# Routing scratch out of the weight ring, and a new order of the expert weight loads, in a hybrid attention and MoE step

**Trace summary.** How to read it: one execution, slowest core, us unless ns; L and a number is a source line. 1 busy time by engine, 2 the same in 40 slices (tenths; PEclk the granted TensorE clock), 3 DMA queues, 4 the chain that set the end, 5 groups by cost and what they waited for, 6 DMA issues and landing times. The chain is left out here.

```text
span 1295.6 us, 22102 instructions
## 1 busy us (share of the span) xinstructions
PE 1132.0 (87%) x8219; PEld 788.4 (61%) x8220; DVE 547.1 (42%) x1081; ACT 472.9 (36%) x913; POOL 271.6 (21%) x392
## 2 busy tenths in 40 slices
PE   5999999999878999998789699963899998689926
PEld 4999999999835666666466488842333332223302
DVE  4442114303455777777353445447223322223317
ACT  4421122122135666766443422210544442334412
POOL 1001121110021344577000111110122211111103
PEclk9999999999958999999887899985899998789978
DMA  5302222220050000000655622128598899998547
GB/s 188 121 30 75 74 75 88 92 79 27 1 195 10 9 10 10 9 9 10 208 212 172 195 82 99 44 85 338 206 338 312 323 397 364 340 379 352 221 155 288
DMA packets 72993, 201.51 MB, mean 156 GB/s; under 512 B 11033, under 2 KB 31769, under 8 KB 64720
## 3 DMA queue, kind: packets, MB, share of 16 engines
q1 hardware_dynamic: 61056, 169.64, 36.0%
q0 software_dynamic: 11856, 30.75, 6.5%
HBM read 176.11 MB, written 32.37 MB: 161 GB/s over the span
## 5 line engine op out<-in xcount | busy, mean ns | idle before, releaser
L565 PE MATMUL psP<-w_hi,xn_hi 128*128 128x256 f32 (+1 forms) x864 | 249.0, 288 | 3.0 <-DVE xn_lo L449 2.0
L565 PE MATMUL psP<-w_lo,xn_hi 128*128 128x256 f32 (+1 forms) x864 | 243.5, 282 | 0.0
L565 PE MATMUL psP<-w_hi,xn_lo 128*128 128x256 f32 (+1 forms) x864 | 242.6, 281 | 0.0
L2193 PE MATMUL psG<-w_gu,xgT 128*64 x384 | 186.6, 632 | 26.3 <-DVE xgT L2302 23.9
L2195 PE MATMUL psG<-gu_right,xgT 128*64 128x512 f32 x384 | 186.6, 632 | 0.0
L565 PEld LDWEIGHTS psP<-w_hi,xn_hi 128*128 128x128 f32 (+1 forms) x864 | 157.4, 182 | 4.1 <-DVE xn_lo L449 2.4
L565 PEld LDWEIGHTS psP<-w_lo,xn_hi 128*128 128x128 f32 (+1 forms) x864 | 157.4, 182 | 0.0
L565 PEld LDWEIGHTS psP<-w_hi,xn_lo 128*128 128x128 f32 (+1 forms) x864 | 157.2, 182 | 0.0
L2193 PEld LDWEIGHTS psG<-w_gu,xgT 128*64 128x64 f32 x384 | 52.5, 144 | 134.6 <-issue 134.6
L2244 ACT ACTIVATE gu_right<-w_gu 128x1024 f32 x100 | 102.0, 1049 | 71.1 <-DMA w_gu<-in_w_up 46.3
L360 ACT ACTIVATE nat<-psP 128x256 f32<-128x256 f32 (+1 forms) x104 | 39.9, 383 | 231.4 <-PE psP L565 231.4
(11 more groups left out here) (314 smaller groups left out, 1980.7 us busy)
## 6 DMA issues: line engine op xcount, KB each, us to landing
w_gu<-in_w_gate SPq DMA_DIRECT2D x32, 1024.0 KB, 8.5
w_gu<-in_w_up SPq DMA_DIRECT2D x32, 1024.0 KB, 9.5
w_dn<-in_w_down SPq DMA_DIRECT2D x32, 1024.0 KB, 7.8
w<-in_w_in SPq DMA_DIRECT2D x18, 512.0 KB, 3.7
y<-expert_rows SPq DMA_DIRECT2D x16, 512.0 KB, 11.0
Kc<-in_cache_sb_k SPq DMA_DIRECT2D x4, 1024.0 KB, 7.1
Vc<-in_cache_sb_v SPq DMA_DIRECT2D x8, 512.0 KB, 8.3
Kc<-in_cache_diff_k SPq DMA_DIRECT2D x4, 1024.0 KB, 10.6
```

The lines of the kernel that those rows point to most:

```text
L565: last = nc.tensor.matmul(psP[0:m, u % NPS, 0:BW], x[:, c, tok], y[b % 2][:, c, :], start=first, stop=final)
L2193: nc.tensor.matmul(psG[0:HALF_T, :].rearrange("p (o g f) -> p o g f", o=1, g=2), xgT[:, c, 0:HALF_T], gu5[:, ds(left % RING, 1), :, c, :], ...
```

**Old kernel.**

- time, median of 3 runs: 1292.96 us (1287.59 to 1299.79)
- profiled execution, its own time: 1297.41 us
- its span in the trace: 1295.6 us
- TensorE busy: 1132.0 us, 87% of the span
- mean granted clock of TensorE: 0.925 of full speed
- VectorE, ScalarE, GpSimd busy: 42%, 36%, 21%
- DMA, mean rate: 156 GB/s
- longest weight loads, issue to landing: gate 8.5, up 9.5, down 7.8 us (medians of 32)

**Reference program.**

```python
g_idx = argmax(g_logits)                       # 1 of 4 groups
top_p, top_i = lax.top_k(softmax(e_logits), 2) # 2 of its 8 experts
expert_id = g_idx[:, None] * 8 + top_i

def expert(acc, ew):                           # for each of 32 experts
    wg, wu, wd, gate = ew                      # 1024x256, 1024x256, 256x1024, f32
    h = jax.nn.silu(xf @ wg) * (xf @ wu)
    return acc + (h @ wd).astype(jnp.float32) * gate[:, None], None
```

**Change tried.** The scratch of the routing stage (`in_row`, `in_tile`, `cmp`) gets memory of its own instead of lying in the fifth slot, and all five slots are loaded in the routing stage. In the expert stage, the order of the refills is gate and up of expert e, then down of expert e-1, each behind its own wait; before, it was gate, up and down of the same expert.

```diff
 RING = 5
-EARLY = 4
@@ route
-    spare = g["w_dn"][:, (RING - 1) * EC * D:RING * EC * D]
-    in_row = spare[:, 0:HOT * P].rearrange("p (n f) -> p n f", n=HOT)
-    in_tile = spare[:, HOT * P:HOT * P + 2 * NT * MAPT].rearrange("p (n f) -> p n f", n=2 * NT)
-    unused = (RING - 1) * 2 * KC * DE
-    cmp = g["w_gu"][0:1, unused:unused + 2 * MAPT * NE].rearrange("p (a e) -> p a e", e=NE)
+    in_row = sb(st, "in_row", [P, HOT, P])
+    in_tile = sb(st, "in_tile", [P, 2 * NT, MAPT])
+    cmp = sb(st, "cmp", [1, 2 * MAPT, NE])
@@ route, blk.sync
-        for e in range(EARLY):
+        for e in range(RING):
             load_gate_up(sp, nc, A, g, e)
             load_down(sp, nc, A, g, e)
@@ experts, blk.sync
-        for e in range(EARLY, RING):
+        def passes_with(e):
+            return sp.value_load(g["freed_by"][0:1, e:e + 1], min_val=1, max_val=MAXT)
+
+        def refill_down(e):
+            sp.wait_ge(y_full, passes_with(e - RING))
+            load_down(sp, nc, A, g, e)
+
+        for e in range(RING, NE):
+            sp.wait_ge(gu_part, passes_with(e - RING) * PARTS)
             load_gate_up(sp, nc, A, g, e)
-            load_down(sp, nc, A, g, e)
-        for e in range(RING, NE):
-            done = sp.value_load(g["freed_by"][0:1, e - RING:e - RING + 1], min_val=1, max_val=MAXT)
-            sp.wait_ge(gu_part, done * PARTS)
-            load_gate_up(sp, nc, A, g, e)
-            sp.wait_ge(y_full, done)
-            load_down(sp, nc, A, g, e)
+            if e > RING:
+                refill_down(e - 1)
+        refill_down(NE - 1)
```

**Outcome.** New time over old: 0.9893, so faster.

| | before | after |
|---|---|---|
| median | 1293.18 us (1287.59 to 1299.79) | 1279.68 us (1275.54 to 1285.11) |
| span of the profiled execution | 1295.6 us | 1277.1 us |
| granted clock of TensorE, mean | 0.925 | 0.931 |

The ratio is 0.9893, with a 95% interval of 0.9858 to 0.9929: 9.2 to 18.4 us faster.

The account below looks back on a forecast made before the run. The prediction took weight transfers to limit the expert stage from about 1040 us, with queue order holding back earlier loads. It summed 1293 - 17 (new order) + 1 (later first gather) = 1277 us, range 1267 to 1289.

Parts of the forecast that it names:

- The stage is bound by transfers from about 1040 us, and the end moves by what the up of expert 25 gains.: Expert stage: transfers limit from about 1040 us; nothing starves after the up of expert 25, so the end moves 17 us.
- the 16 us of starvation that were to remain: Expert stage, six tiles between the two hidden-state copies: of 32.8 us spent waiting for weights, some 16 us would remain.
- Gate 14 goes out at 1022 and gate 15 at 1034; from there the queue runs without a gap at 9.06 us per expert.: Expert-stage load queue: gate 14 follows the down of 12 at 1022, gate 15 at 1034, then 9.06 us per expert.
- What ran ahead of the stretch was held back by the order, so the head start carries the gain.: Ahead of the starved tiles: queue order, not bandwidth, held loads back; gates 13 and 14 left at 1021.95 and 1033.94.
- the sum: Up of expert 25 in the expert stage: 1034 + 10 x 9.06 + 13 = 1137.6, against 1154.58.
- Seventeen us for the order.: Expert-stage refills: the new order brings the up of expert 25, and so the end, 17 us earlier.
- The fifth early expert buys little and costs about 1 us.: Loading expert 4 in routing buys little, the ring being full long before 1040; it may delay the first gather about 1 us.
- The rival, that the first gather lands up to 5 us late and that downs behind their successor's gate and up starve the second product: Expert stage: gather up to 5 us late, late downs give back 17 us and cost 10 more: 1307 us; chance of slower 0.05.

**Why the prediction was right, and where its reason was not.**

The main cause: in the stretch where tiles hold two experts each (tiles 12 to 17 of 24, measured from the hidden-state copy of tile 11 to that of tile 17), the refill queue no longer stops for a down whose slot is not yet free. With the old order the queue waited there 15.8 us in all for second products, the DMA ran at 362 GB/s, and six tiles took 104.8 us; with the new order there is no such wait, the DMA runs at 405 GB/s, and the six tiles take 84.1 us. With nothing but the new order from expert 16 on (and five early experts, as in the change) the six tiles took 90.2 us and the kernel 1280.1 us, so this gives 14.6 of the 20.7 us; with the new order only up to expert 15, 104.7 us and 1294.4 us; with five early experts and the old order throughout, 106.1 us and 1296.4 us. The first and the last of these three differ only in the order from expert 16 on, and that is worth 15.9 us in the stretch and 16.2 us in the medians.

Why a stopped queue costs so much follows from the program's order and the rows. The second product of a tile runs behind the first product of the next tile, and in this stretch that first product is itself short of weights. A down that waits for this second product holds back the gates behind it, which are the weights that a later first product will lack: before, the down of 20 went out at 1102.22, 10 us behind the load ahead of it, and gate 21 only then, at 1103.33. So the queue waits for TensorE and TensorE for the queue, and 10.07 us went by per expert, against 8.92 without the stops.

Point by point:

- *The stage is bound by transfers from about 1040 us, and the end moves by what the up of expert 25 gains.* The second half held, the first only with the new order. Before, the stops of the queue set the pace as well: the DMA ran at 362 GB/s, and at 405 once they were gone. The page's DMA digits, read as 8 to 9, are 9 in the slices of the stretch and 8 already in the two slices ahead of it, where tiles took 12.0 us. With the stretch 20.7 us shorter, the last hidden-state copy came 18.6 us sooner (1215.42 against 1234.06), as did tile 17's; the tiles behind it stay at 12.0 us. Of the 16 us of starvation that were to remain, 12.1 did (84.1 less six tiles of 12.0).
- *Gate 14 goes out at 1022 and gate 15 at 1034; from there the queue runs without a gap at 9.06 us per expert.* They went out at 1025.3 and 1036.0, with the stage 2.1 us later, and the pace from gate 16 to gate 25 was 8.92 us. Size and order were right.
- *What ran ahead of the stretch was held back by the order, so the head start carries the gain.* The first half held: gate 14 left 8.7 us sooner (1025.3 against 1033.9). The second half is the step that fails. In the sum gate 15 leaves at 1034 instead of 1043.4, a head start of 9.4 of the 17 us; the other 7.6 come from a queue without gaps for experts 16 to 25, and were not priced on their own. Measured, it is the other way round: with the new order from expert 16 on and next to no head start, 14.6 of the 20.7 us were won, and the head start brought the other 6.1 (90.2 less 84.1, one trace each, and not to be seen in the medians). The head start given alone, by the new order up to expert 15, made tile 14 come 6 us sooner and was lost again: 1294.4 us, no faster than before. That run lost most of it at its own switch of orders, so what a full lead is worth under the old order stays open.
- *Seventeen us for the order.* Measured 20.7, so mis-sized by 3.7. The up of 25 was in at 1137.3 (the issue of the up of 26, which waits for it), against 1154.3 before and the 1137.6 of the sum. But the stage ran 2.1 us late by then, so counted from the stage it gained 19.1 us, and tile 17 gained 1.6 more.
- *The fifth early expert buys little and costs about 1 us.* It wins nothing: alone, with the old order, it gave 1296.4 us, 0.43% slower (0.12 to 0.73%). Its cost was mis-sized: 3.4 us. The first gather, issued at 901.09, now runs beside expert 4's three loads, issued at 895.80, 898.30 and 900.82 (loads took 7.5 to 8.1 us from issue to landing there), and the first transpose comes 7.9 us behind the gather's issue instead of 4.5; it was 7.9 with the early expert alone and 4.7 with the order alone. The Trainium skill, in "DMA: Bandwidth & Descriptors", section "Issuing engines are not separate DMA queues", says that transfers started by GpSimd and by SyncE run on the same 16 engines and interleave; it gives no price, and the 3.4 us agree with it. The two kernels with four early experts also keep the routing scratch in the ring, so the move of the scratch was not timed by itself.
- *The rival, that the first gather lands up to 5 us late and that downs behind their successor's gate and up starve the second product (1307 us; 1293 + 5 + 10 is 1308).* The late gather came, at 3.4 us; the starved second product did not: in the expert stage TensorE waited 2.4 us in all for the copied down weights, before and after alike.

The traces give 20.7 - 3.4 = 17.3 us for the change, the forecast was 16, and the medians gave 13.5 with an interval that holds all three. That 16 came so near is in part luck: the gain was put 3.7 us too low and the cost 2.4 us too low, and the two offset each other. The order alone ran at 1270.4 us, below the full change; from the first gather on, 3 us of that difference are seen in the traces, and the rest stays open.

**What to carry to other kernels.**

In a queue that issues in order, look for the load whose wait ends last and ask what stands behind it: sort the loads by when their slots come free, not by which belong together. A head start into a starved stretch and the gaps within it are two terms: price them apart, since here the gaps were worth more than twice the lead, and a lead given alone was lost before it paid. An early prefetch into idle time is not free if a small transfer on the critical path, here the first gather, starts before it has drained.

**What the runs showed of the hardware.**

The gather that starts the expert stage, then the first transpose (start us, us), before and after:

```profile
902.42 1.13 POOL L1857 DMA_INDIRECT xg<-normed_scratch,token_idx  x1 [0.99 <-POOL token_idx L1854]
...
906.92 1.94 PE L2169 MATMUL psXe<-const,xg 128*128 128x128 f32 x8 [10.72 <-PEq L181]
```

```profile
901.09 1.13 POOL L1856 DMA_INDIRECT xg<-normed_scratch,token_idx  x1 [0.97 <-POOL token_idx L1853]
...
909.01 1.94 PE L2170 MATMUL psXe<-const,xg 128*128 128x128 f32 x8 [14.12 <-PEq L180]
```

With three loads of 1 MB in flight beside it, a gather of at most 512 KB (128 rows of 1,024 f32) reached its reader 3.4 us later. It took 7.9 us in each of the four kernels with five early experts, and 4.5 and 4.7 us in the two with four.

The granted clock of TensorE follows the stalls of the stretch: a mean of 0.87 of full speed over the stretch before, 0.94 after, and 1.00 (2.4 GHz) in the tiles behind it, where TensorE did not wait. The first products' mean fell from 632 to 614 ns with it. What the lower clock cost in the stretch was not timed by itself: TensorE was busy there for 83.2 us before and 76.6 after, with the same 350 matmuls counted, and how much of the 20.7 us goes back to this is open. With the new order up to expert 15 it was busy 79.7 us and the stretch was no shorter.
